# Low halves of the weights made by an accumulating DMA instead of VectorE, in the last feed-forward part

## The diff under test

In the last feed-forward part VectorE no longer subtracts. ScalarE writes two tiles: `wh` as before, then `wl = -raw`, rounded in the same way (`scale=-1.0`). GpSimd waits for it and issues a DMA that adds `raw` to `wl` in place. The products of steps 141 to 173 and the loads of steps 142 to 173 wait for that DMA (`lo_land`) where they waited for VectorE; step 140 keeps the old way. GpSimd's additions of squares are put among the issues in the last four steps.

```diff
+            def split_negative(u, s):
+
+                if isinstance(u, int) and u >= U_END:
+                    return
+                split_hi(u, s)
+                eng.activation(wl[s][:, :, :], raw[s][:, :, :], ACT.Copy, scale=-1.0).then_inc(w_neg, 1)
...
+            def split_sum(u, s):
+
+                if isinstance(u, int) and u >= U_END:
+                    return
+                wait_apart(eng, w_neg, 2 * (u - U_FFN[2] - 1) + s + 1, passed)
+                eng.dma_start(f32(wl[s][:, :, :]), raw[s][:, :, :], accum_op=ALU.add).then_inc(lo_land[s], 16)
...
-            def load(u, s):
-                wait(eng, w_lo, 2 * (u - 1) + s + 1)
+            def load(u, s, summed=False):
+                if summed:
+                    eng.wait_ge(lo_land[s], 16 * (u - 1 - U_FFN[2]))
+                else:
+                    wait(eng, w_lo, 2 * (u - 1) + s + 1)
...
                     if k == 0:
-                        eng.wait_ge(w_lo, 2 * u + s + 1)
+                        if summed:
+                            eng.wait_ge(lo_land[s], 16 * (u - U_FFN[2]))
+                        else:
+                            eng.wait_ge(w_lo, 2 * u + s + 1)
                         wait(eng, evac[s], u)
...
                         else:
-                            split_lo(v + 1, 0)
                             eng.wait_ge(used, 2 * v + 2)
                             eng.wait_ge(evac[0], v + 1)
                             eng.wait_ge(a_lo, n + f)
                             eng.tensor_tensor(csb[:, :], G[1][:, :], sgt[:, :], ALU.mult).then_inc(evac[1], 1)
-                            split_lo(v + 1, 1)
...
                     else:
+                        u = U_FFN[2] + sum(PARTS[:part]) + part * (KD // 2)
+                        split_sum(u + n + 1, 0)
+                        split_sum(u + n + 1, 1)
                         eng.wait_ge(a_hi, m + 1)
```

More of the change, by code:

```diff
@@ L245, in build_program @@
         done, stored = sem("done"), sem("stored")
+        w_neg = sem("w_neg")
+        lo_land = [sem("lo_land0"), sem("lo_land1")]
         passed = sem("passed")
@@ L314, in _ @@
                 at = u + PARTS[1]
-            with eng.Fori(at, U_END) as v:
+            with eng.Fori(at, U_FFN[2] + 2) as v:
                 load(v, 0)
                 load(v, 1)
+            with eng.Fori(U_FFN[2] + 2, U_END) as v:
+                load(v, 0, True)
+                load(v, 1, True)
             for n in range(KD):
@@ L345, in pair @@
                         n = 2 * (u - u0) + s
-                        split_hi(u + 1, s)
+                        (split_negative if last else split_hi)(u + 1, s)
                         wait_apart(eng, evac[s], u + 1, passed)
@@ L477, in ffn @@
                 u, f = U_FFN[which], FT * which
+                split = split_hi if which < 2 else split_negative
                 for part, nt in enumerate(PARTS):
@@ L480, in ffn @@
                         n = v - u
-                        split_hi(v + 1, 0)
+                        split(v + 1, 0)
                         if which < 2:
@@ L492, in ffn @@
                             eng.activation(sgt[:, :], G[0][:, :], ACT.Silu).then_inc(evac[0], 1)
-                            split_hi(v + 1, 1)
+                            split(v + 1, 1)
                             wait_apart(eng, evac[1], v + 1, passed)
@@ L618, in operand_lo, with residual @@
                                          ALU.subtract).then_inc(lo_sem, 1)
-            def residual(u0, gate=None, x_before=None, x2_before=None, gains=None, gains2=None, last=False):
+            def residual(u0, gate=None, x_before=None, x2_before=None, gains=None, gains2=None, last=False, split=True):
                 def pair(u):
@@ L629, in pair @@
                                                      ALU.mult, ALU.add).then_inc(evac[s], 1)
-                        split_lo(u + 1, s)
+                        if split:
+                            split_lo(u + 1, s)
                         if gains is not None:
@@ L800, in ffn @@
                     if part < len(PARTS) - 1:
-                        residual(u, gate=M_G2 if which == 2 else None)
+                        residual(u, gate=M_G2 if which == 2 else None, split=which < 2)
                     else:
@@ L1034, in _ @@
             modulated(KD, M_SH2, yh, yl, KD, 5 * KD)
-            ffn(2, lambda u: residual(u, gate=M_G2, last=True))
+            ffn(2, lambda u: residual(u, gate=M_G2, last=True, split=False))
             statistic(S_OUT, EPS)
@@ L1152, in ffn @@
                     f += nt
+                    if which == 2:
+                        u = U_FFN[2] + sum(PARTS[:part + 1]) + part * (KD // 2)
+                        with eng.Fori(0, KD // 2 - (part == 2)) as i:
+                            for s in range(2):
+                                split_sum(i + (u + 1), s)
+                                if part == 2:
+                                    add_square(s, 2 * i + s + 8 * rnd)
+                        if part == 2:
+                            for s in range(2):
+                                add_square(s, KD - 2 + s + 8 * rnd)
                     if which < 2 and part == 0:
@@ L1156, in ffn @@
                                 fold_ada(2 * w + (j + nt) + s, s)
-                add_round(rnd, second=which == 1)
+                if which < 2:
+                    add_round(rnd, second=which == 1)
             def taps(t):
@@ L1217, in _, with product @@
         def _(eng):
-            def product(u, s, src_h, src_l, ready, before, kt=KD, ks=None):
+            def product(u, s, src_h, src_l, ready, before, kt=KD, ks=None, summed=False):
                 for k in (range(kt) if ks is None else ks):
                     if k == 0:
-                        eng.wait_ge(w_lo, 2 * u + s + 1)
+                        if summed:
+                            eng.wait_ge(lo_land[s], 16 * (u - U_FFN[2]))
+                        else:
+                            eng.wait_ge(w_lo, 2 * u + s + 1)
                         wait(eng, evac[s], u)
@@ L1229, in product, with steps @@
                         mm.then_inc(used, 1)
-            def steps(u0, pairs, src_h, src_l, ready, before, kt=KD):
+            def steps(u0, pairs, src_h, src_l, ready, before, kt=KD, summed=False):
                 with eng.Fori(u0, u0 + pairs) as u:
                     for s in range(2):
-                        product(u, s, src_h, src_l, ready, before, kt)
+                        product(u, s, src_h, src_l, ready, before, kt, summed=summed)
             def both(u, src_h, src_l, ready, before):
@@ L1469, in ffn @@
                         both(u, src_h, src_l, x_lo, x_before)
-                        steps(u + 1, nt - 1, src_h, src_l, x_lo, x_before)
+                        steps(u + 1, nt - 1, src_h, src_l, x_lo, x_before, summed=which == 2)
                     if which < 2 and part < 2:
@@ L1477, in ffn @@
                     elif part > 0:
-                        steps(u, nt, src_h, src_l, x_lo, x_before)
+                        steps(u, nt, src_h, src_l, x_lo, x_before, summed=which == 2)
                     u += nt
@@ L1484, in ffn @@
                         for s in range(2):
-                            product(w + u, s, hid_h, hid_l, a_lo, f, nt)
+                            product(w + u, s, hid_h, hid_l, a_lo, f, nt, summed=which == 2)
                             if which < 2 and part == 0:
```

## The computation

```python
h2 = rms_norm(x, norm_ffn_g[l]) * (1.0 + sc2) + sh2
a, bgate = jnp.split(jnp.einsum('bsd,df->bsf', h2, w_ffn_in[l]), 2, axis=-1)
x = x + g2 * jnp.einsum('bsf,fd->bsd', jax.nn.silu(a) * bgate, w_ffn_out[l])
```

## Baseline

| what | value |
| --- | --- |
| time, median of two runs | 2374.85 us (2374.56 and 2375.13) |
| span of the profiled execution | 2370.6 us |
| TensorE busy, whole span | 2226.0 us (94%) |
| VectorE busy, whole span | 1219.5 us (51%) |
| ScalarE busy, whole span | 834.9 us (35%) |
| GpSimd busy, whole span | 855.1 us (36%) |
| mean granted TensorE clock | 0.974 of full speed |

### Profiler output for the unedited kernel

How to read it: one execution, slowest core, us unless ns; L and a number is a source line. 1 busy time by engine, 2 the same in 40 slices (tenths; PEclk the granted TensorE clock), 3 DMA queues, 4 the chain that set the end, 5 groups by cost and what they waited for, 6 DMA issues and landing times.

```text
span 2370.6 us, 30515 instructions
## 1 busy us (share of the span) xinstructions
PE 2226.0 (94%) x9836; PEld 1766.6 (75%) x9836; DVE 1219.5 (51%) x1392; ACT 834.9 (35%) x1160; POOL 855.1 (36%) x626
## 2 busy tenths in 40 slices
PE   7999999999999999999999997987789897999997
PEld 5777678888887777778888875766567786888886
DVE  4444344445345444345444347899997454232323
ACT  4444445322234333345222243421112533522222
POOL 3010016776023222137864144557755101101012
PEclk9999999999999999999999998999899998999998
DMA  3111113443232111124443231221122222222222
GB/s 137 45 44 44 45 62 134 149 160 133 98 99 88 46 52 45 36 99 149 165 144 115 98 108 43 95 74 62 62 80 88 71 97 71 95 94 96 97 97 97
DMA packets 59663, 214.24 MB, mean 90 GB/s; under 512 B 6624, under 2 KB 6752, under 8 KB 59488
## 3 DMA queue, kind: packets, MB, share of 16 engines
q1 hardware_dynamic: 59616, 213.63, 26.8%
HBM read 211.51 MB, written 2.10 MB: 90 GB/s over the span
## 4 chain that ended last, share of the span: by engine, by line
PE 77%; DVE 12%; issue 6%; ACT 2%; POOL 2%; DMA 1%; DVEq 1%; SPq 0%; ACTq 0%; POOLq 0%
PE G L1225 22%; PE G L1227 21%; PE G L1226 21%; PE O L1361 3%; PE Z L1308 3%; DVE wl L612 3%; DVE acc L834 2%; DVE rstd L834 2%; PE Z L1341 2%; PE Z L1328 1%; ACT wh L332 1%; DVE sq L955 1%; DMA raw<-stream 1%; PE T L1385 1%; DVE sp L689 1%
## 5 line engine op out<-in xcount | busy, mean ns | idle before, releaser
L1225 PE MATMUL G<-xh,wh 128*128 128x512 f32 x1648 | 663.4, 403 | 70.0 <-DVE wl L612 55.5
L332 ACT ACTIVATE wh<-raw 128x1024 fp32r<-128x1024 f32 x348 | 368.9, 1060 | 1022.7 <-PE G L1227 957.1
L1227 PE MATMUL G<-xh,wl 128*128 128x512 f32 x1648 | 651.0, 395 | 0.0
L1226 PE MATMUL G<-xl,wh 128*128 128x512 f32 x1648 | 651.0, 395 | 0.0
L612 DVE TENSOR_TENSOR wl<-raw,wh 128x1024 fp32r<-128x1024 f32 x348 | 523.7, 1505 | 225.2 <-ACT wh L332 221.5
L1225 PEld LDWEIGHTS G<-xh,wh 128*128 128x128 f32 x1648 | 315.6, 191 | 159.7 <-DVE wl L612 75.0
L1225 PE MATMUL G<-yh,wh 128*128 128x512 f32 x960 | 381.8, 398 | 27.7 <-DVE wl L612 19.0
L1226 PE MATMUL G<-yl,wh 128*128 128x512 f32 x960 | 376.9, 393 | 0.0
L1227 PE MATMUL G<-yh,wl 128*128 128x512 f32 x960 | 376.8, 393 | 0.0
L1227 PEld LDWEIGHTS G<-xh,wl 128*128 128x128 f32 x1648 | 314.8, 191 | 67.8
L1226 PEld LDWEIGHTS G<-xl,wh 128*128 128x128 f32 x1648 | 315.8, 192 | 63.4 <-issue 0.7
(11 more groups left out here) (169 smaller groups left out, 2311.5 us busy)
## 6 DMA issues: line engine op xcount, KB each, us to landing
raw<-stream SPq DMA_DIRECT2D x348, 512.0 KB, 3.3
araw<-ada_w SPq DMA_DIRECT2D x48, 512.0 KB, 4.0
h<-x_t SPq DMA_DIRECT2D x8, 256.0 KB, 7.4
out_t<-h SPq DMA_DIRECT2D x8, 256.0 KB, 2.2
con<-const_d SPq DMA_DIRECT2D x1, 1536.0 KB, 10.1
vec<-vec_d SPq DMA_DIRECT2D x1, 212.0 KB, 2.7
```

Of the source, the lines that this page charges most:

```text
L332: eng.activation(wh[s][:, :, :], raw[s][:, :, :], ACT.Copy).then_inc(w_hi, 1)
L1225: eng.matmul(G[s][:, :], wh[s][:, k, :], src_h[:, k, :], start=k == 0, stop=False)
L1226: eng.matmul(G[s][:, :], wh[s][:, k, :], src_l[:, k, :], start=False, stop=False)
L1227: mm = eng.matmul(G[s][:, :], wl[s][:, k, :], src_h[:, k, :], start=False, stop=k == kt - 1)
```

## Measured

| | before | after |
| --- | --- | --- |
| time, median of two runs | 2374.85 us | 2451.94 us (2451.42 and 2452.46) |
| span of the profiled execution | 2370.6 us | 2449.6 us |
| VectorE busy, whole span | 1219.5 us | 1136.1 us |
| ScalarE busy, whole span | 834.9 us | 895.7 us |
| GpSimd busy, whole span | 855.1 us | 904.2 us |

The changed kernel is slower by 77.1 us, 1.0325 times the time before by these medians. VectorE was relieved of 83 us, and none of it came back.

A forecast was written before the change was run, and what follows sets the result against it. TensorE was taken to set the time from about 2010 us; an 8.2 us turn-over no longer fits inside the other slot's 5.44 us product. 81 us in 29 pairs plus 16 us in four make 97 us: 2472 us, range 2405 to 2590.

The forecast's parts named there:

- VectorE's time is worth nothing here: From about 2010 us, VectorE's subtraction lies off the path inside the other slot's 5.44 us product; removing it gives nothing back.
- The turn-over: Per weight slot: start 0.2, two ScalarE copies 2.1, GpSimd's issue 1.0, adding transfer 4.9, together 8.2 us, exceeding 5.44 us.
- The product: TensorE's product out of one slot in the last feed-forward part: 5.44 us with eight k tiles, 4.08 us with six.
- The sum: Added time over pairs of products: 2.8 us in 29 pairs, 4.1 us in four; 81 + 16 = 97 us, so 2472 us.
- The way to the other side: Adding transfer lands and issues like a load, turn-over 5.9 us: 22 us lost, 2397 us; chance of within 2%: 0.15.

## Afterwards

### Why the prediction was right, and where its sizes were off

The main cause, as measured: a weight slot must be made ready while TensorE multiplies out of the other slot, 5.44 us, and the adding DMA lengthened that turn-over, from the end of a slot's product until its next tile is ready, from 2.4 us to 7.17 us. TensorE waited out the rest before every product: a pair of products took 12.97 us, where it had been 10.88, and the kernel 77.1 us more. When VectorE did the addition in place of the DMA, with ScalarE's second copy kept, the pair was 10.89 us and the time 2374.01 us; when the DMA copied the same 512 KB and did not add, landing (from the issue's start until the data are there) went from 4.5 to 2.9 us and the loss from 77 to 30 us, in one run.

- **VectorE's time is worth nothing here.** Right. Its subtraction ended well inside the other slot's product. 83 us less of VectorE's work shortened nothing.
- **The turn-over, forecast at 8.2 us.** The mechanism was right, the size 1.0 us too large. Forecast were 0.2 us to start, 2.1 us for two copies, 1.0 us for GpSimd's issue and 4.9 us for the transfer. Measured were 0.02, 2.02, 0.58 and 4.51 us and 0.04 us to TensorE; the 4.51 us already hold GpSimd's issue instruction of 0.86 us. The term that was mis-sized is issue and transfer together: 5.9 us forecast, 5.1 us measured. The transfer was taken to fill the engines for two passes of 1.6 us and filled them for 2.8 us, and the issue, set at 1.0 us ahead of the landing time, is for the most part inside it.
- **The product, taken as unchanged at 5.44 us.** It became 5.75 us, because TensorE now starts each product after a wait: the first matmul has none ahead of it to overlap with and held the chain for 0.50 us and not 0.23. Together: 0.3 us more and 1.0 us less than forecast make 2.1 us a pair in place of 2.8.
- **The sum, 81 us for 29 pairs of eight k tiles and 16 us for the last four, of six, so 2472 us.** In the trace 28 of the 29 cost 59 us. The other one, the first of the changed steps, cost 5.4 us, more than the 2.8 us forecast for a pair: TensorE waited 6.76 us there for the first sum, where it had waited 2.42 us. The last four cost 17.7 us, and that this is near 16 us is partly luck: the turn-over was forecast too long, but three of the landings there took 5.2 to 5.9 us, with loads beside them, and TensorE's clock fell twice. The time was 2451.94 us, inside the range of 2405 to 2590 us.
- **The way to the other side, an adding transfer as fast as a load: 22 us lost, 2397 us.** This was the right rival: with a plain copy of the same bytes the kernel lost 30.0 us. An adding transfer is slower than a copy, 4.5 us to landing against 2.9 us. The Trainium skill, page "DMA: Bandwidth & Descriptors", section "Anatomy of one DMA — SWDGE (gpsimd) path", gives a fit of 2.0 us plus bytes over 436e3, an estimate of 3.2 us for 512 KB. The trace bears it out roughly for the plain copy (2.9 us) and not for the adding transfer (4.5 us); the measurement decides.
- **Were the DMA engines too busy?** No. With the same adding transfers off TensorE's path the engines were 80% busy and TensorE was full for 100 us on end; in the changed kernel they were 66 to 69% busy. With only half of each sum left in the path, and the low copy made first, the pair was 10.93 us. An adding transfer with no load beside it landed after 4.5 us like the others.
- **Still open.** Making the low copy first took one copy of 0.97 us out of the chain and shortened the pair by 0.66 us; landing (4.72 us for 4.51) and TensorE's start (0.24 us for 0.04) gave the rest back. Why they did was not isolated.

### What to carry to other kernels

With two buffers, a producer step is free only while the whole turn-over (wait, every copy, issue and landing) is shorter than the consumer's work in the other buffer; add up that chain before moving a step, for the busy share of the engine that is relieved says nothing about it. A DMA that computes takes its place in such a chain with its time to landing, here 4.5 us, and not with its engines' share. It fits where the slack is that long, or where the transfer is cut until it fits, as the half transfer did.

### What the runs showed of the hardware that was not expected

- Adding costs the DMA engines over twice a plain copy: 2.8 us for 512 KB, where a plain copy from SBUF to SBUF on the same queue took 1.3 us and a load from HBM 1.6 us. An adding transfer of 256 KB took 1.5 us. The landing was longer than that by 1.6 to 1.8 us in all three (4.5, 2.9 and 3.3 us).
- GpSimd started the issue 0.58 us after ScalarE's copy had ended, and its issue instruction took 0.86 us; for the plain copy of the same size it took 0.53 us, for the half adding transfer 0.86 us again.
- Waits of about 0.8 us between products did not lower TensorE's clock: in the changed kernel the windows from 2050 to 2400 us all show a granted clock of 1.00. Longer waits cost some clock, but not each of them. Around the idle of 6.76 us in the first changed step the clock was at the lower of its two levels (1.2 GHz), and eleven matmuls behind it took 0.63 us where 0.39 us is the rule; in the kernel before, a wait of 2.42 us at the same place was followed by seven of them. In the last four pairs of the changed kernel waits of 1.86 and 2.98 us were followed by such matmuls, waits of 1.80 and 2.38 us were not. The timeline of the changed kernel at the first of these places is filtered to TensorE:

```profile
2003.67 0.80 PE L1264 MATMUL G<-yh,wh 128*128 128x512 f32 x1 [6.76 <-DMA wl<-raw]
2004.26 0.63 PE L1265 MATMUL G<-yl,wh 128*128 128x512 f32 x1
...
2008.53 0.63 PE L1266 MATMUL G<-yh,wl 128*128 128x512 f32 x1
```
